# Spreading the bias rows from SBUF by eight transfers instead of by way of memory, in an eight-core decoder layer

## The chip, the cores and the metric

The kernel runs on the eight cores of one Trainium2 chip. Every core computes its own 64 of the 512 tokens and nothing is exchanged between cores. The metric is the device time in microseconds (us) of the slowest core.

## The reference, cut to what matters

One decoder layer: a pooling mixer and a block-sparse attention (512 tokens, so at most two key blocks of 256, and top 3 takes whatever is past) share one input projection and one output projection. A squared-ReLU MLP follows. The part that this case is about is the relative-position bias that is added to the attention logits.

```python
def t5_bucket(dist):
    n = jnp.maximum(dist, 0)
    max_exact = NUM_BUCKETS // 2                       # 16
    n_safe = jnp.maximum(n, max_exact).astype(jnp.float32)
    large = max_exact + (jnp.log(n_safe / max_exact) / math.log(MAX_DISTANCE / max_exact)
                         * (NUM_BUCKETS - max_exact)).astype(jnp.int32)
    return jnp.where(n < max_exact, n, jnp.minimum(large, NUM_BUCKETS - 1))
...
s_own = (jnp.einsum('bhcd,bhnd->bhcn', q_c, k_own) * scale
         + bias_table[:, t5_bucket(dist_own)][None])
s_own = jnp.where(dist_own >= 0, s_own, -jnp.inf)
...
for i in range(DEPTH):
    h = rmsnorm(x, g_mix_pre[i])
    z = h @ w_in[i]                                    # 1024 x 2048: u, q, k, v
    y_pool = rmsnorm(pool_mixer(u, w_pool[i], pool_scale[i]), g_pool_out[i])
    y_attn = rmsnorm(moba_attention(q, k, v, rel_bias), g_attn_out[i])
    x = x + rmsnorm(concat([y_pool, y_attn]) @ w_out[i], g_mix_post[i])
    h = rmsnorm(x, g_mlp_pre[i])
    ff = jnp.square(jax.nn.relu(h @ w_up[i])) @ w_down[i]
    x = x + rmsnorm(ff, g_mlp_post[i])
```

## The kernel before, in words

Each engine has its own hand-written list of instructions; semaphores order them. The order is what the code says, there is no scheduler.

The input rows come first (four transfers into `x_tok`), and are turned and scaled into `hT`. The input weights `w_in` arrive as eight row chunks of 1 MB, one transfer each. ScalarE (ACT) turns each chunk into a rounded half-precision part (`in_hi`, line 408) and VectorE (DVE) into the remainder (`in_lo`, line 567). TensorE (PE) multiplies with three passes for each chunk: keys at line 747, values at line 775, queries at line 757 and the pooled columns at line 765. The first four of sixteen 1 MB chunks of `w_up` (the first factor of the MLP) are split in the same way, ahead of their use: `up_hi` on ACT, line 434, and `up_lo` on DVE, line 592. So ACT's list holds, after the last `in_hi`: `up_hi` 0 to 3, the core's own rows `x_own` (line 459), `up_hi` 4 to 7, and only then the copy of the queries out of PSUM (line 466, `q_tok`), for which PE waits before it turns them (line 876). DVE's list holds `up_lo` 0 to 3, four shuffles that spread gain rows over the partitions (line 572, the mask's row first), two more operations on these rows (lines 632 and 634), `up_lo` 4 to 7, and the copies of the turned queries into `q_blocks` (line 644).

All large loads are issued by SyncE (SP) into one queue (q1), in the order `x`, `w_in`, `w_up` 0 and 1, small gain rows, `pool_m`, `wp`, `w_up` 2 and 3, `w_out`, the rest of `w_up`, `w_down`. GpSimd (POOL) issues transfers into a queue of its own (q0), only those that carry the bias.

The bias. A core's 64 queries see the 192 nearest keys (`NEAR`) with a bias that varies with distance, and for all keys further off with a constant, taken out of the table beforehand. Along a diagonal of scores the distance is the same, so one row of 255 numbers holds all the biases of one head. PE makes these rows for eight heads with one product (line 856), DVE copies them out of PSUM into `diag_row`, eight partitions of the tile `mgg` (line 624), and sets `diag_copied`. POOL then spreads them: partition i of the tile `bias` wants the 192 numbers of a head's row that begin at number i, for 64 partitions i, two heads side by side in the partitions (0 to 63 and 64 to 127) and four pairs behind each other. POOL adds the mask's row (line 376) as soon as both the rows and the shuffle of the mask are there, and DVE adds the bias to the scores (line 579).

Of the kernel before, what the change touches and what calls it, by code (L numbers as in the profile page):

```python
# [5 lines left out]
F32 = mybir.dt.float32  # L6
# [9 lines left out]
TOK = SEQ // CORES  # L16
# [9 lines left out]
NPAIR = 4  # L26
NHEAD = 2 * NPAIR
# [5 lines left out]
NEAR = 192  # L33
FAR = SEQ - NEAR
SPAN = 256
# [34 lines left out]
def hybrid_layer(nc, x, x_own_in, w_in, w_pool, rel_bias, w_out, w_up, w_down, gains, bucket_rows, pool_matrix, out):  # L70
    ctx = ExitStack()
    with ctx:
        def sb(name, shape, dt=F32):
            return ctx.enter_context(nc.sbuf_tensor(name, shape, dt))

        def sem(name):
            return ctx.enter_context(nc.semaphore(name))
# [8 lines left out]
        bias = sb("bias", [P, NPAIR, NEAR])  # L86
# [40 lines left out]
        onehot, diag_row = mgg[0:BUCKETS + 1, 0:SPAN], mgg[0:NHEAD, SPAN:2 * SPAN]  # L127
# [12 lines left out]

        psum = ctx.enter_context(nc.psum_tensor("psum", [P, 8, HALF], F32))
        bank = [psum[:, i, :] for i in range(8)]
        rows_dram = nc.dram_tensor("diag_rows_dram", (NHEAD, SPAN), F32, kind="Internal").ap()

        x_in = [sem(f"x_in{t}") for t in range(NT)]
        w_in_in = [sem(f"w_in_in{c}") for c in range(N_IN)]
        w_out_in = [sem(f"w_out_in{i}") for i in range(N_OUT)]
        w_up_in = [sem(f"w_up_in{n}") for n in range(N_UP)]
        w_down_in = [[sem(f"w_down_in{n}_{j}") for j in range(1 if n < N_DOWN - 2 else 2)] for n in range(N_DOWN)]
        gain_in, post_in, table_in, pool_in, own_copied, rows_out, bias_in, y_stored = (  # L150
            sem(n) for n in ("gain_in", "post_in", "table_in", "pool_in", "own_copied", "rows_out", "bias_in", "y_stored"))
        consts, pool_step, dve_step = sem("consts"), sem("pool_step"), sem("dve_step")
        gT_mm, gT_ready, row_ready = sem("gT_mm"), sem("gT_ready"), sem("row_ready")
        rows_clear = sem("rows_clear")
# [172 lines left out]
        def _(pool):  # L327
            steps = [0]

            def link(ins):  # L330
                steps[0] += 1
                ins.then_inc(pool_step, 1)
                pool.wait_ge(pool_step, steps[0])
# [28 lines left out]
                nc.gpsimd.tensor_tensor(r_x[:, t:t + 1], shifted[:, t:t + 1], nhalf, ALU.pow).then_inc(rx_ready, 1)  # L362

            pool.wait_ge(diag_copied, 1)
            pool.dma_start(rows_dram, diag_row).then_inc(rows_out, 16)
            link(nc.gpsimd.memset(q_blocks[:], 0.0))
            pool.sem_inc(consts, 1)
            pool.wait_ge(rows_out, 16)
            for h in range(2):
                pool.dma_start(bias[h * TOK:(h + 1) * TOK, :, :],  # L370
                               bass.AP(rows_dram.tensor, h * SPAN,
                                       [[1, TOK], [2 * SPAN, NPAIR], [1, NEAR]])).then_inc(bias_in, 16)
            pool.wait_ge(bias_in, 32)
            pool.wait_ge(row_ready, 1)
            for p in range(NPAIR):
                nc.gpsimd.tensor_tensor(bias[:, p, :], bias[:, p, :], rows[:, R_MASK, FAR:],
# [679 lines left out]
```

## Time and profile before

| what | value |
|---|---|
| median of 2 runs | 169.42 us (169.33 to 169.51) |
| the profiled execution's own time | 169.91 us |
| its span on the slowest core, core 1 | 167.8 us |
| spans of the eight cores | 166.2 to 167.8 us |
| PE busy, of the span | 157.0 us (94%) |
| DVE, ACT, POOL busy | 62.4, 60.2, 14.3 us |
| data moved by a core | 49.45 MB, mean 295 GB/s |

The span runs from the first to the last instruction of the slowest core. The profiled execution took 2.1 us more than its span and 0.5 us more than the median of the runs. Times of instructions below are counted from the start of the span.

### The profile page before, as it was taken

The page shows a single profiled execution, that of the slowest core. Times are in us where ns is not written, and L with a number is a line of the kernel's source. Part 1 is how long each engine was busy: PE and PEld are TensorE (multiplying, and loading weights), DVE is VectorE, ACT ScalarE, POOL GpSimd, SP SyncE. Part 2 cuts the span into 40 slices and gives each one's busy share as a digit, 9 for nine tenths or more (in the row PEclk, how much of TensorE's full clock was granted, in tenths as well). Part 3 has the DMA queues.
Part 4 walks back from the last instruction along what each step waited for, and adds up shares of the span by engine and source line. Part 5 has one row for each costly group of instructions (what it writes and reads, how often), then busy time and mean ns, then how long its engine had stood idle before and what let it go on. Part 6 is the DMA issues. An engine that isn't in the chain of part 4 may idle for free.

```text
span 167.8 us, 2146 instructions; the slowest of 8 cores (166.2 to 167.8 us)
## 1 busy us (share of the span) xinstructions
PE 157.0 (94%) x869; PEld 73.9 (44%) x869; DVE 62.4 (37%) x103; ACT 60.2 (36%) x91; POOL 14.3 (9%) x41
## 2 busy tenths in 40 slices
PE   6798799999999999999999899999999999999970
PEld 6797334444444465465537443333333433333310
DVE  4039999975599648931105600000000000000012
ACT  3466997545676954432021300140116500000020
POOL 5413020300023000020011001000000000000000
PEclk9999999999999999999999998888888888888886
DMA  4999999989999999999999999999999999960002
GB/s 130 243 309 338 334 336 353 352 268 341 307 354 349 324 328 360 322 340 348 340 338 359 332 326 332 320 348 350 336 348 344 336 334 353 343 222 31 0 0 63
DMA packets 9089, 49.45 MB, mean 295 GB/s; under 512 B 1023, under 2 KB 1672, under 8 KB 4472
## 3 DMA queue, kind: packets, MB, share of 16 engines
q1 hardware_dynamic: 8840, 48.79, 86.8%
q0 software_dynamic: 160, 0.40, 1.0%
q8 instruction: 7, 0.11, 0.3%
q10 hardware_dynamic: 80, 0.13, 0.2%
q14 instruction: 2, 0.02, 0.1%
HBM read 49.05 MB, written 0.27 MB: 294 GB/s over the span
## 4 chain that ended last, share of the span: by engine, by line
PE 84%; DVE 5%; DMA 3%; ACT 3%; issue 2%; POOL 1%; DVEq 0%; ACTq 0%
PE psum L969 20%; PE psum L936 15%; PE psum L747 13%; PE psum L775 12%; PE psum L765 4%; PE psum L834 4%; DMA x_tok<-in_x_dram 3%; PE psum L947 3%; PE psum L757 2%; PE psum L787 2%; ACT hidden L395 2%; PE psum L738 2%; PE psum L959 2%; DVE hT L562 1%; PE psum L731 1%
## 5 line engine op out<-in xcount | busy, mean ns | idle before, releaser
L969 PE MATMUL psum<-weights,aT 128*64 128x512 f32 x112 | 29.8, 700 | 0.0
L775 PE MATMUL psum<-weights,hT 128*128 128x512 f16 x96 | 22.4, 379 | 0.6 <-DVE weights L567 0.6
L747 PE MATMUL psum<-hT,weights 128*128 128x512 f16 x96 | 22.0, 379 | 0.4 <-DVE weights L567 0.4
L711 DVE TENSOR_TENSOR mgg<-psum,rows 128x256 f32<-128x256 f32 x1 | 0.4, 424 | 57.7 <-ACT hidden L437 57.7
L567 DVE SCALAR_TENSOR_TENSOR weights<-weights,stat 128x512 f16<-128x512 f32 (+2 forms) x17 | 19.9, 1213 | 2.8 <-ACT weights L408 2.6
L408 ACT ACTIVATE weights<-weights,stat 128x512 f16<-128x512 f32 (+2 forms) x17 | 17.5, 1089 | 4.8 <-DMA weights<-in_w_in_dram 4.8
L969 PEld LDWEIGHTS psum<-weights,aT 128*64 128x64 f32 x112 | 9.0, 157 | 19.8 <-issue 19.8
L936 PE MATMUL psum<-weights,aT 128*64 128x512 f32 x64 | 17.5, 698 | 0.0
L747 PEld LDWEIGHTS psum<-hT,weights 128*128 128x128 f16 x96 | 9.2, 98 | 12.0 <-DVE hT L562 0.9
L775 PEld LDWEIGHTS psum<-weights,hT 128*128 128x128 f16 x96 | 9.3, 99 | 11.2 <-issue 0.8
L738 PE MATMUL psum<-ident 128*128 128x128 f32 x64 | 9.8, 315 | 1.6 <-POOLq L341 1.6
L437 ACT ACTIVATE hidden<-psum 128x512 f32<-128x512 f32 x1 | 0.6, 597 | 27.5 <-PE psum L969 27.5
L738 PEld LDWEIGHTS psum<-ident 128*128 128x128 f32 x64 | 9.0, 226 | 2.4 <-POOLq L341 1.6
L731 PE MATMUL psum<-diag,x_tok 128*128 128x128 f32 x64 | 7.9, 280 | 1.7 <-DVE diag L547 1.7
L936 PEld LDWEIGHTS psum<-weights,aT 128*64 128x64 f32 x64 | 4.9, 154 | 9.7 <-issue 9.6
L731 PEld LDWEIGHTS psum<-diag,x_tok 128*128 128x128 f32 x64 | 7.4, 192 | 2.2 <-DVE diag L547 2.1
L516 ACT ACTIVATE aT<-psum 128x512 f32<-128x512 f32 x4 | 2.3, 597 | 15.5 <-PE psum L959 15.5
L434 ACT ACTIVATE weights<-weights 128x1024 f16<-128x1024 f32 x6 | 6.1, 1051 | 4.2 <-DMA weights<-in_w_up_dram 3.0
L510 ACT ACTIVATE hidden<-psum,stat 128x512 f32<-128x512 f32 x4 | 2.7, 678 | 13.4 <-PE psum L936 13.4
L592 DVE SCALAR_TENSOR_TENSOR weights<-weights 128x1024 f16<-128x1024 f32 x6 | 7.1, 1221 | 1.1 <-ACT weights L434 1.1
L834 PE MATMUL psum<-weights,yT 128*64 128x512 f32 x32 | 7.2, 594 | 0.0
L381 POOL TENSOR_TENSOR stat<-stat 128x1 f32<-128x1 f32 x5 | 2.8, 552 | 50.4 <-DVE stat L597 50.4
(141 smaller groups left out, 157.3 us busy)
## 6 DMA issues: line engine op xcount, KB each, us to landing
weights<-in_w_down_dram SPq DMA_DIRECT2D x14, 1024.0 KB, 27.9
weights<-in_w_up_dram SPq DMA_DIRECT2D x12, 1024.0 KB, 22.1
weights<-in_w_in_dram SPq DMA_DIRECT2D x8, 1024.0 KB, 18.3
weights<-in_w_out_dram SPq DMA_DIRECT2D x4, 1024.0 KB, 22.7
x_tok<-in_x_dram SPq DMA_DIRECT2D x4, 512.0 KB, 7.3
hT<-in_w_up_dram SPq DMA_DIRECT2D x2, 1024.0 KB, 20.7
x_tok<-in_w_up_dram SPq DMA_DIRECT2D x2, 1024.0 KB, 20.8
hT<-in_w_down_dram SPq DMA_DIRECT2D x4, 512.0 KB, 24.8
```

The costliest lines, as they stand in the source:

```text
L408: nc.scalar.activation(in_split(c, part, 0), place(c)[:, in_columns(part)], ACT.Copy, scale=g_ws[:, c:c + 1]).then_inc(in_hi_done, 1)
L434: nc.scalar.activation(up_split(m, 0), up_raw(m), ACT.Copy, scale=WS).then_inc(up_hi_done, 1)
L567: nc.vector.scalar_tensor_tensor(out=in_split(c, part, 1), in0=place(c)[:, in_columns(part)], scalar=g_ws[:, c:c + 1], in1=in_split(c, par ...
L592: nc.vector.scalar_tensor_tensor(out=up_split(m, 1), in0=up_raw(m), scalar=WS, in1=up_split(m, 0), op0=ALU.mult, op1=ALU.subtract).then_in ...
L731: ins = nc.tensor.matmul(x_bank(t, c // 4)[:, c % 4, :], x_tok[:, t, c * P:(c + 1) * P], diag[:, t, :], start=True, stop=True)
L738: nc.tensor.matmul(to[:, 0:P], ident[:], ident[:], start=True, stop=True)
L747: ins = nc.tensor.matmul(score_bank(p), w_uqk[:, c, w, 2 * HALF + p * P:2 * HALF + (p + 1) * P], hT[:, :, a, c, :], start=c == 0 and n == ...
L765: ins = nc.tensor.matmul(u_bank[0:REACH, :], hT[:, NT - 1, a, c, P - REACH:], w_uqk[:, c, w, 0:HALF], start=c == 0 and n == 0, stop=c == K ...
L775: ins = nc.tensor.matmul(v_bank(t), hT[:, t, a, c, :], w_v[:, c, w, :], start=c == 0 and n == 0, stop=c == KC - 1 and n == 2)
L834: ins = nc.tensor.matmul(to[h * TOK:(h + 1) * TOK, :], yT[:, c, :], place(OUT_PLACE[c // 2])[:, at:at + HALF], start=c % NG == 0, stop=c % ...
L936: ins = nc.tensor.matmul(to[h * TOK:(h + 1) * TOK, :], h2T[:, c, :], place(UP_PLACE[n])[:, at:at + HALF], start=c == 0, stop=c == KC - 1)
L969: ins = nc.tensor.matmul(ff_bank[h * TOK:(h + 1) * TOK, :], aT[:, f, :], place(DOWN_PLACE[n])[:, at:at + HALF], start=f == 0, stop=f == NF ...
```

## The change

The buffer in memory, the write to it and the two loads from it are gone. POOL issues eight transfers instead, straight from `diag_row` in SBUF to `bias` in SBUF. Transfer n reads partition n of `diag_row`: 64 windows of 192 numbers (768 bytes), each begun one number after the one before, and writes them to 64 partitions of `bias`. Together they carry the same 8 x 64 x 768 bytes = 393 KB as the two loads did. POOL waits for all eight before it adds the mask, and its clearing of `q_blocks` stands behind the eight issues instead of between the write and the loads.

```diff
-        rows_dram = nc.dram_tensor("diag_rows_dram", (NHEAD, SPAN), F32, kind="Internal").ap()
...
             pool.wait_ge(diag_copied, 1)
-            pool.dma_start(rows_dram, diag_row).then_inc(rows_out, 16)
+
+            for n in range(NHEAD):
+                head = diag_row[n:n + 1, 0:NEAR]
+                pool.dma_start(bias[n % 2 * TOK:(n % 2 + 1) * TOK, n // 2, :],
+                               bass.AP(head.tensor, head.offset, [head.ap[0], [1, TOK], [1, NEAR]])).then_inc(bias_in, 16)
             link(nc.gpsimd.memset(q_blocks[:], 0.0))
             pool.sem_inc(consts, 1)
-            pool.wait_ge(rows_out, 16)
-            for h in range(2):
-                pool.dma_start(bias[h * TOK:(h + 1) * TOK, :, :],
-                               bass.AP(rows_dram.tensor, h * SPAN,
-                                       [[1, TOK], [2 * SPAN, NPAIR], [1, NEAR]])).then_inc(bias_in, 16)
-            pool.wait_ge(bias_in, 32)
+            pool.wait_ge(bias_in, NHEAD * 16)
             pool.wait_ge(row_ready, 1)
```

POOL's instructions around the bias, before, from the last step on the input rows on:

```order
L362 TENSOR_TENSOR stat<-stat 128x1
L365 DMA diag_rows_dram<-mgg 8x256
L366 MEMSET q_blocks 128x512
L370 DMA bias<-diag_rows_dram 64x4x192 x2
L376 TENSOR_TENSOR bias<-bias,rows 128x192 x4
L381 TENSOR_TENSOR stat<-stat 128x1 x5
```

The same place of POOL's list with the change (lines are two or fewer lower, since lines went):

```order
L361 TENSOR_TENSOR stat<-stat 128x1
L367 DMA bias<-mgg 64x1x192 x8
L369 MEMSET q_blocks 128x512
L374 TENSOR_TENSOR bias<-bias,rows 128x192 x4
L379 TENSOR_TENSOR stat<-stat 128x1 x5
```

One write and two loads became eight transfers from `mgg` (the tile that holds `diag_row`), and the memset now stands behind them all. The lists of PE, DVE, ACT and SP are the same as before.

## Rows read from the trace of the kernel before

**Rows 1.** The page: busy times of PE; the span in 40 slices.

```profile
PE 157.0 (94%) x869; PEld 73.9 (44%) x869; DVE 62.4 (37%) x103; ACT 60.2 (36%) x91; POOL 14.3 (9%) x41
...
PE   6798799999999999999999899999999999999970
...
DMA  4999999989999999999999999999999999960002
```

**Rows 2.** The chain that ended last, in order: start, us, what.

```profile
20.11 2.75 PE psum L747 x12
...
50.24 2.59 PE psum L747 x12
...
55.34 0.45 PE psum L757 x6
...
56.56 2.59 PE psum L747 x12
59.16 0.22 PE psum L876 x2
59.37 1.29 PE psum L775 x6
60.67 0.84 PE psum L883 x8
61.51 3.49 PE psum L787 x8
```

**Rows 3.** Timeline of POOL: start, us, engine, line, what, [idle before and its releaser].

```profile
24.14 0.74 POOL L365 DMA_DIRECT2D diag_rows_dram<-mgg  x1 [9.50 <-DVE mgg L624]
24.88 0.55 POOL L366 MEMSET q_blocks<- 128x512 f32 x1
30.64 1.28 POOL L370 DMA_DIRECT2D bias<-diag_rows_dram  x2 [5.21 <-DMA diag_rows_dram<-mgg]
49.49 2.24 POOL L376 TENSOR_TENSOR bias<-bias,rows 128x192 f32<-128x192 f32 x4 [17.58 <-DVE rows L572]
```

**Rows 4.** Line 370, the two loads, from issue to landing.

```profile
DMA to landing us min/median/max: 8.8/9.6/10.4
```

**Rows 5.** Timeline of ACT, 30 to 57 us.

```profile
30.20 2.19 ACT L408 ACTIVATE weights<-weights,stat 128x1536 f16<-128x1536 f32 x2 [0.79 <-DMA weights<-in_w_in_dram]
33.29 2.19 ACT L408 ACTIVATE weights<-weights,stat 128x1536 f16<-128x1536 f32 x2 [0.90 <-DMA weights<-in_w_in_dram]
37.60 2.19 ACT L408 ACTIVATE weights<-weights,stat 128x1536 f16<-128x1536 f32 x2 [2.12 <-DMA weights<-in_w_in_dram]
...
45.24 2.00 ACT L434 ACTIVATE weights<-weights 128x1024 f16<-128x1024 f32 x2 [1.43 <-DMA weights<-in_w_up_dram]
...
50.87 2.00 ACT L434 ACTIVATE weights<-weights 128x1024 f16<-128x1024 f32 x2 [1.57 <-DMA weights<-in_w_up_dram]
53.97 2.19 ACT L434 ACTIVATE weights<-weights 128x1024 f16<-128x1024 f32 x2 [1.10 <-DVE weights L592]
56.07 0.37 ACT L466 ACTIVATE mixed<-psum 128x256 f32<-128x256 f32 x1
```

**Rows 6.** Timeline of DVE, 46 to 63 us.

```profile
46.32 2.36 DVE L592 SCALAR_TENSOR_TENSOR weights<-weights 128x1024 f16<-128x1024 f32 x2 [1.07 <-ACT weights L434]
...
52.66 4.76 DVE L592 SCALAR_TENSOR_TENSOR weights<-weights 128x1024 f16<-128x1024 f32 x4
59.41 1.25 DVE L644 COPY q_blocks<-psum 64x128 f32<-64x128 f32 x4 [1.99 <-PE psum L876]
...
62.97 0.36 DVE L579 TENSOR_TENSOR psum<-psum,bias 128x192 f32<-128x192 f32 x1
```

**Rows 7.** DMA queues, 100 to 120 us: packets, MB, share of 16 engines.

```profile
q1 hardware_dynamic: 921, 6.70, 99.6%
```

**Rows 8.** DMA queues, 35 to 41.2 us.

```profile
DMA packets 323, 1.79 MB, mean 288 GB/s; under 512 B 58, under 2 KB 58, under 8 KB 154
...
q1 hardware_dynamic: 194, 1.38, 66.1%
q0 software_dynamic: 128, 0.39, 25.1%
```

**Rows 9.** DMA queues, 35.4 to 37.4 us.

```profile
DMA packets 78, 0.41 MB, mean 205 GB/s; under 512 B 10, under 2 KB 10, under 8 KB 47
...
q0 software_dynamic: 37, 0.16, 39.0%
q1 hardware_dynamic: 41, 0.25, 34.6%
```

**Rows 10.** DMA queues, 165.8 to 167.8 us: the two stores of the output.

```profile
q1 hardware_dynamic: 79, 0.13, 33.5%
q10 hardware_dynamic: 80, 0.13, 17.2%
```

**Rows 11.** Two stretches: us, busy PE, PEld, DVE, ACT, POOL, clock, DMA share, GB/s.

```profile
28.00:34.00 6.00, 6.00 (x36) 2.65 (x34) 5.86 (x6) 4.31 (x5) 1.28 (x2) 1.00 1.02 348
35.00:41.00 6.00, 6.00 (x33) 2.71 (x32) 4.18 (x4) 2.67 (x3) 0.00 (x0) 1.00 0.91 283
```

More of the change, by code:

```diff
@@ L149, in hybrid_layer @@
         w_down_in = [[sem(f"w_down_in{n}_{j}") for j in range(1 if n < N_DOWN - 2 else 2)] for n in range(N_DOWN)]
-        gain_in, post_in, table_in, pool_in, own_copied, rows_out, bias_in, y_stored = (
-            sem(n) for n in ("gain_in", "post_in", "table_in", "pool_in", "own_copied", "rows_out", "bias_in", "y_stored"))
+        gain_in, post_in, table_in, pool_in, own_copied, bias_in, y_stored = (
+            sem(n) for n in ("gain_in", "post_in", "table_in", "pool_in", "own_copied", "bias_in", "y_stored"))
         consts, pool_step, dve_step = sem("consts"), sem("pool_step"), sem("dve_step")
```

## The prediction, made before the changed kernel was run

> **What bounds the kernel now.** Read the busy times and the slices first. PE is busy 157.0 of 167.8 us, and its digit is 9 in nearly every slice; the DMA line is just as full up to slice 36 [rows 1]. Two resources look full, so the next view has to say which one sets the end. The chain in order of time runs on PE from 20.11 us on, piece after piece without a wait [rows 2], up to the score stage and beyond. The loads are a full queue, but one that runs ahead of PE. What matters for this change is how far ahead.
>
> Then follow the bias. POOL issues the write at 24.14 us, the two loads at 30.64, and adds the mask at 49.49 [rows 3]. The last load lands 10.4 us after its issue at the latest [rows 4], so at 41.0. POOL's add did not wait for it but for DVE's shuffle of the mask's row (the bracket behind the row of line 376). DVE first needs the biased rows at 62.97 [rows 6]. The four adds take 2.24 us, so the bias rows could land at about 60 us before anyone on the way to the end noticed. They have 19 us in hand. The way to memory and back that the change removes is hidden twice over, and **an earlier bias is worth nothing**.
>
> Last, the slack of the weight stream. The tightest place is ACT's list. A chunk of w_up lands and lets ACT start at 45.24. DVE follows at 46.32, spreads the gain rows, and comes to the next remainders at 52.66 [rows 6]. ACT waits for these (1.10 us, releaser DVE) and starts at 53.97, which puts the copy of the queries at 56.07 to 56.44 [rows 5]. PE wants it at 59.16 [rows 2]. So the stream has **2.7 us of slack** there (59.16 less 56.44), and everything later than that is PE's wait, one for one. Earlier chunks have more. The chunks at 33.29 and 37.60 need up to 4 us of ACT and DVE behind them and are used at 50.24 and 55.34 [rows 5, 2], a slack of over 12 us each.
>
> **The change part by part.** The write and the two loads go. On POOL that takes away 0.74 and 1.28 us of issue [rows 3], and from queue q0 0.39 MB of loads and 8 KB of write.
>
> Eight issues come in. Two took 1.28 us and one 0.74 [rows 3], so eight take 5.1 to 5.9 us, from 24.14 to about 30. The memset of q_blocks moves behind them, from 24.88 to about 30. DVE needs it at 59.41 [rows 6]; 29 us of other work hide it. Nothing else stands on POOL's list until 49.49. Cost: nothing. Without that cover it would be 5 us on POOL.
>
> The bytes are the question. The same 393 KB (8 x 64 x 768 bytes) now go from SBUF to SBUF through the same 16 DMA engines that carry the weights. What differs is the source: each transfer reads a single partition, with all 16 engines at once. No row of before shows that, so it has to be bounded.
>
> The lower bound is the loads of before. Their source is also a small place that all engines read, 8 KB in memory, and they were through within 6.2 us (35 to 41.2) [rows 8]. They already cost something. Queue q1 moved 1.38 MB in these 6.2 us. At the 335 GB/s of an undisturbed stretch, 6.70 MB in 20 us [rows 7], it would have moved 2.08 MB. So the stream lost 0.70 MB, or **2.1 us**, which falls away with the change whatever takes its place. The stretch view says the same, 283 GB/s against 348 [rows 11]. If SBUF as a source costs what memory did, the two cancel and the change costs nothing.
>
> The upper bound takes one partition to serve all 16 engines together no faster than a single engine draws. The row of an engine that reads SBUF is the second store: 0.13 MB in 17.2% of 16 x 2.0 us, 5.5 us of engine time, so 23.8 GB/s [rows 10]. At that pace 393 KB take **16.5 us**. With the 20.9 GB/s of an engine in the weight stream (335/16) [rows 7] it would be 18.8 us. The loads' issue at 30.64 and their bytes behind 35 [rows 3, 8] put some 4.7 us between issue and first byte, so the eight would run from about 29 to 45 us.
>
> What the weights get meanwhile is read from the rows in which both queues run. In 35.4 to 37.4 us, where the loads were at their slowest, the shares are 39.0% and 34.6%, together 74%, at 205 GB/s [rows 9]. Engines that carry a slow q0 packet carry nothing else, and part of their time no packet at all. So the queues take turns, and a slow packet holds up the fast queue. Over the whole 6.2 us, 128 packets of q0 are 96 with data and 32 that raise a semaphore (two transfers, 16 engines), and q1 moved 1.38 MB beside them: 14.4 KB for each data packet [rows 8]. The eight transfers are 128 portions (8 x 16 engines), so some 1.84 MB of weights pass in 16.5 us, where 5.53 MB would have (16.5 x 335). Lost: 3.69 MB, **11.0 us** of the stream.
>
> The sum. The stream is later by 11.0 less 2.1, 8.9 us, at 45.24 and behind it. The slack takes 2.7. PE waits **6.2 us** ahead of line 876, which nothing behind it can give back, since PE is full from there to the end [rows 1]. DVE's four remainders (52.66 to 57.42, [rows 6]) shift by the same 8.9 and the copies of line 644 still end when PE wants them, at 61.51 in the old times [rows 2]. Bias rows at 45 us remain far from 60. The profiled execution, 167.8 us of span and 2.1 around it, becomes 176.1. It stood 0.5 us above the median of 169.42, so the forecast is **175.6 us**.
>
> Why the upper bound and not the lower: the lower one's row spreads its reads over 8 KB of memory, and had packets slow enough to leave a quarter of the engines' time empty even so [rows 9]; the new source is narrower, 1 KB in one partition at a time.
>
> A page's rule bears on this. The Trainium skill, SBUF — State Buffer, section "Door 1: The DMA port swizzle", says that transfers reach SBUF by ports that each serve eight partitions, and that one confined to partitions 0 to 3 got 27.6 GB/s. No row here shows such a transfer. By that figure the eight take 14.2 us as an estimate, the stream loses 8.7 us instead of 11.0, and the time is 173.4 us. This rule speaks against the change, like the upper bound, and is close to it in price.
>
> **The rivals.**
>
> *Cancelling.* SBUF answers 16 engines on one partition as fast as memory did or faster, and the 0.39 MB cost the stream 1 to 4 us instead of 11. For it speaks that the second store drew 0.13 MB from SBUF with no sign of a queue (17.2% against 33.5% for the first, the same bytes [rows 10]). Against it: those stores read 64 partitions each, not one, and the first shows twice the time for the same bytes. The stream is then less than 2.7 us later, PE waits for nothing: **169.4 us**, no change.
>
> *Half held.* The reads are slow, but an engine lets more weight packets by than in rows 8, or the partitions overlap. The stream is 3 to 6 us late, PE waits 0.3 to 3.3 us: **171 us**. Against it: in rows 9 it was the other way round.
>
> *Worse turns.* With the turns of rows 9 (0.25 MB beside 37 packets, 6.8 KB each) 0.87 MB pass; the loss is 13.9 us and PE waits 9.1: **178.5 us**. This is the upper part of my own case.
>
> *Faster.* It would need a wait on the bias, on POOL or on loads in PE's chain. There is none behind 20.11 us [rows 2]. The 2.1 us of stream that come free only widen a slack. **169.4 us** or a trifle below; a gain of over 2% has no place to come from.
>
> *The bias itself late.* The eight would have to take over 30 us, 13 GB/s, before DVE waited at 62.97. PE would then already be waiting for the weights.
>
> **How the numbers follow.** Slow and held, 172.9 to 178.5 us, likeliest 175.6: 0.56. Cancelling: 0.36. Half held: 0.06, most of it within 2%. Faster: 0.02. A measurement of this kernel can tell about 2% (3.4 us) from no change. That gives 0.02 for faster, 0.41 within 2%, 0.57 slower. To hold 8 in 10 the range has to reach both large cases, so it goes from 168.9, the no-change case with its scatter, to 178.7, just beyond the worse turns.
>
> **What the profile after would show.** For my case: queue q0 with packets from about 29 to 45 us, DMA GB/s well under 200 in slices 7 to 10, ACT's starts of rows 5 later by 8 to 9 us from 45.24 on, a wait of about 6 us on PE at line 876's successor with ACT's line 466 as releaser, and all that follows shifted by that. POOL's mask add would still follow DVE's shuffle. For the cancelling case: q0 done by 36 us, GB/s in the 200s at worst, and the chain on PE unbroken. The forecast is wrong if one partition feeds 16 engines at much over 24 GB/s, or if the engines pass weights while a slow read is open. It is too low if PE's clock, 1.00 up to that point [rows 11], falls after a wait that long.

## The result, and the profile after

| | before | with the change |
|---|---|---|
| median | 169.71 us (10 runs, 169.33 to 169.93) | 170.76 us (11 runs, 170.06 to 182.99) |
| ratio to before | | 1.0071, 95% interval 1.0050 to 1.0092 |
| the profiled execution's own time | 169.91 us | 169.51 us |
| its span, slowest core | 167.8 us, core 1 | 167.7 us, core 3 |

The changed kernel is slower by 1.2 us (0.7%), where 6.2 were forecast. The 170.76 lies in the range given, 168.9 to 178.7. That is well within 2%, but the interval keeps clear of 1. Ratios, here and below, leave disturbed runs out, so a median can stand apart from its ratio.

The profiled execution was shorter than any of the eleven timed runs of the changed kernel, so the 1.2 us do not show in its span. They have to be looked for core by core. First the page of after, the lines that answer to [rows 1, 10]:

```profile
PE 158.0 (94%) x869; PEld 75.1 (45%) x869; DVE 62.4 (37%) x103; ACT 59.6 (36%) x91; POOL 16.6 (10%) x46
...
DMA  4998999999999999999999999999999999981002
GB/s 135 250 309 276 358 336 352 228 303 398 319 324 330 325 352 352 346 344 336 344 352 350 338 328 338 319 319 332 334 342 352 344 332 359 330 281 67 0 0 63
...
q1 hardware_dynamic: 8840, 48.79, 86.1%
q0 software_dynamic: 256, 0.39, 2.3%
```

One slice is marked, the eighth (29 to 34 us): 228 GB/s. The forecast had four slices well under 200. Queue q0 took 2.3% of 16 engines' span. That is 61 us of engine time for 128 packets of data, 0.48 us each. At the forecast's pace of 23.8 GB/s for all 16 together it would have been near 16.5 x 16 = 264 us.

The stretches that answer to [rows 11] (us, busy PE, PEld, DVE, ACT, POOL, clock, DMA share, GB/s):

```profile
28.00:34.00 6.00, 6.00 (x37) 2.57 (x35) 3.93 (x5) 4.03 (x4) 0.90 (x2) 1.00 1.02 271
35.00:41.00 6.00, 6.00 (x33) 2.67 (x31) 3.08 (x4) 2.51 (x3) 0.00 (x0) 1.00 1.00 349
```

The dip has moved forward: 271 against 348 in the first stretch, 349 against 283 in the second. So the dip of the two loads went away as forecast, and another one came.

The queues while the eight are under way, 28 to 33 us, against [rows 8]:

```profile
DMA packets 255, 1.23 MB, mean 246 GB/s; under 512 B 67, under 2 KB 67, under 8 KB 128
...
q1 hardware_dynamic: 143, 1.04, 54.8%
q0 software_dynamic: 112, 0.19, 45.7%
```

and at their slowest, 29 to 31.5 us, against [rows 9]:

```profile
q0 software_dynamic: 69, 0.11, 67.1%
q1 hardware_dynamic: 64, 0.43, 45.5%
```

In these 2.5 us q0 holds two thirds of the engines' time for 0.11 MB: 44 GB/s for all engines together. So the source is slow. But q1 still moves 0.43 MB beside it, 172 GB/s.

POOL's timeline, which answers to [rows 3] (start, us, engine, line, what, [idle before and its releaser]), and the landing of its transfers [rows 4]:

```profile
24.03 4.34 POOL L367 DMA_DIRECT2D bias<-mgg  x8 [9.50 <-DVE mgg L622]
...
50.38 2.24 POOL L374 TENSOR_TENSOR bias<-bias,rows 128x192 f32<-128x192 f32 x4 [21.48 <-DVE rows L570]
...
DMA to landing us min/median/max: 6.0/9.0/12.3
```

The last transfer lands at about 40 us. The mask add still follows DVE's shuffle, and has nothing to do with the bias's arrival.

ACT's timeline against [rows 5]:

```profile
46.11 2.07 ACT L432 ACTIVATE weights<-weights 128x1024 f16<-128x1024 f32 x2 [0.83 <-DMA weights<-in_w_up_dram]
...
53.05 2.00 ACT L432 ACTIVATE weights<-weights 128x1024 f16<-128x1024 f32 x2 [2.81 <-DMA weights<-in_w_up_dram]
56.15 2.00 ACT L432 ACTIVATE weights<-weights 128x1024 f16<-128x1024 f32 x2 [1.10 <-DMA weights<-in_w_up_dram]
58.06 0.36 ACT L464 ACTIVATE mixed<-psum 128x256 f32<-128x256 f32 x1
```

The copy of the queries starts at 58.06 instead of 56.07. The releaser ahead of the last chunk has changed from DVE to the load. The chain on PE, against [rows 2], is still unbroken here:

```profile
56.45 2.59 PE psum L745 x12
59.04 0.22 PE psum L874 x2
59.26 1.29 PE psum L773 x6
60.56 0.84 PE psum L881 x8
```

The copy ends at 58.42 and PE comes at 59.04, so this core, the slowest (core 3), has 0.6 us of slack left. In the kernel before it had 1.9 (copy at 56.56, PE at 58.82). On core 1 none is left. ACT's copy and PE's next step there, in the same execution:

```profile
60.42 0.36 ACT L464 ACTIVATE mixed<-psum 128x256 f32<-128x256 f32 x1
...
60.84 0.44 PE L874 MATMUL psum<-reverse,mixed 128*128 128x128 f32 x2 [1.90 <-ACT mixed L464]
```

This is the wait that the prediction described, with the releaser it named, 1.9 us long instead of 6.2, and on some cores only: core 4 has 0.7, the others none. On cores 2 and 7 PE starts 0.06 us behind the end of the copy, so there the slack is just used up.

The last view is PE's waits on core 1, and the cores' spans with their granted clocks:

```profile
PE psum L967 <- DMA weights<-in_w_down_dram: 3.0, 3, 1.4
PE psum L874 <- ACT mixed L464: 1.9, 1, 1.9
```

```profile
core 0: 160.8 us, clock 0.993
core 1: 163.1 us, clock 0.998
core 2: 167.1 us, clock 0.923
core 3: 167.7 us, clock 0.918
core 4: 162.4 us, clock 0.995
core 5: 161.4 us, clock 0.994
core 6: 166.7 us, clock 0.924
core 7: 167.4 us, clock 0.926
```

There are two kinds of cores. On 0, 1, 4 and 5 the granted clock stays at 1.00 (2.4 GHz) nearly to the end. PE gets ahead of the loads and waits 2.5 to 3.0 us for the last chunks of w_down: there the stream sets the end. On 2, 3, 6 and 7 the clock falls to 0.81 at 100 to 103 us, PE is the slower one from there on, and no such wait exists. In the profiled execution of before all eight cores were of the second kind (mean clocks 0.918 to 0.926), so that the first kind of end could not be seen in it.

The slowest core sets the time, and in this comparison it was always one of the second kind: leaving out the run of 182.99 us, the longest core of each run of the changed kernel has a mean clock of 0.917 to 0.928, while the cores that kept the clock were through in 160.5 to 164.1 us. The 1.2 us were thus lost on cores whose clock falls.

### The profile page after: what moved, and what is told of

Read it like the earlier page. It is cut to its first block, busy times and chain, and to the rows that moved or that the text cites. A ratio compares the mean times of both kernels' runs of the same rounds, so it can differ in the third digit from the quotient of the medians.

```text
span 167.7 us, 2151 instructions; the slowest of 8 cores (160.8 to 167.7 us)
## 1 busy us (share of the span) xinstructions
PE 158.0 (94%) x869; PEld 75.1 (45%) x869; DVE 62.4 (37%) x103; ACT 59.6 (36%) x91; POOL 16.6 (10%) x46
## 4 chain that ended last, share of the span: by engine, by line
PE 88%; DVE 5%; issue 2%; ACT 2%; POOL 1%; POOLq 0%; ACTq 0%; DVEq 0%
PE psum L967 20%; PE psum L934 15%; PE psum L745 13%; PE psum L773 12%; PE psum L736 6%; PE psum L763 4%; PE psum L832 4%; PE psum L945 3%; PE psum L755 2%; PE psum L785 2%; PE psum L957 2%; DVE hT L560 1%; ACT hidden L393 1%; PE psum L729 1%; PE psum L805 1%
## 5 line engine op out<-in xcount | busy, mean ns | idle before, releaser
L736 PE MATMUL psum<-ident 128*128 128x128 f32 x64 | 10.9, 341 | 1.6 <-POOLq L340 1.6
L736 PEld LDWEIGHTS psum<-ident 128*128 128x128 f32 x64 | 10.2, 250 | 2.4 <-POOLq L340 1.6
L508 ACT ACTIVATE hidden<-psum,stat 128x512 f32<-128x512 f32 x4 | 2.7, 679 | 13.4 <-PE psum L934 13.4
(140 smaller groups left out, 159.1 us busy)
```

Source lines behind the costliest of these rows:

```text
L736: nc.tensor.matmul(to[:, 0:P], ident[:], ident[:], start=True, stop=True)
```

## One measure for all runs

The q1 bytes that pass between 28 and 53 us tell how much of the weight stream a variant costs ahead of the critical chunks. The row of core 0, first before, then after, then with no transfers at all:

```profile
q1 hardware_dynamic: 1744, 7.67, 90.2%
```

```profile
q1 hardware_dynamic: 1674, 7.27, 79.4%
```

```profile
q1 hardware_dynamic: 1887, 8.26, 98.1%
```

The mean over the eight cores, and what it is in us at 335 GB/s [rows 7] against the kernel without transfers:

| kernel | source of the 393 KB | q1, MB | stream lost, us |
|---|---|---|---|
| no_transfers | none (bias cleared) | 8.29 | 0 |
| src_apart | partitions 0, 4, ..., 28 | 7.92 | 1.1 |
| src_32apart | partitions 0, 32, 64, 96 | 7.86 | 1.3 |
| src_64rows | 64 partitions | 7.85 | 1.3 |
| rows_apart, rows_apart_late | partitions 0, 4, ..., 28 | 7.80, 7.79 | 1.5, 1.5 |
| before, before_split_late | 8 KB of memory | 7.69, 7.60 | 1.8, 2.1 |
| after, after_again, after_third | partitions 0 to 7 | 7.29, 7.17, 7.03 | 3.0, 3.3, 3.8 |
| copy_early, split_late | partitions 0 to 7 | 7.18, 7.15 | 3.3, 3.4 |
| src_0to7 | partitions 0 to 7 | 7.07 | 3.6 |
| src_one | partition 0 | 6.38 | 5.7 |
| src_0to3 | partitions 0 to 3 | 6.17 | 6.3 |
| twice | partitions 0 to 7, 786 KB | 6.39 | 5.7 |

393 KB at 335 GB/s are 1.2 us, so the best three sources cost no more than their bytes. Before costs 0.6 us or more on top of that, the changed kernel about 2, one group of four partitions 4.5 to 5. The stream with the change is behind by 1.2 to 2.0 us net. The changed kernel alone scatters from 3.0 to 3.8, so differences of less than about 0.8 us between two rows mean little. The kernels ran on several chips, whose times differ by more than the effects, so times are compared only with the runs of before on the same chip.

## The experiments on the source

**The changed kernel again**, on two other chips, as it is.

> The changed kernel once more, on the chip of the runs beside it. Both theories expect what was measured: 1.005 to 1.009 of the kernel before. What is to be seen: ACT's copy of the queries (line 464) at 57.8 to 60.5 us by core instead of 56.1, and on the cores where it comes later than PE's turn of the queries a wait of up to 2 us on PE there.

> The changed kernel on the chip of the runs beside it, as their measure: 1.005 to 1.013 of the kernel before, nearer the upper end where most cores keep the clock at 1.00 to the end.

Measured: 166.7 against 164.47 us, ratio 1.0113 (1.0071 to 1.0155), and 168.07 against 166.34 us, ratio 1.0099 (1.0064 to 1.0135). On both chips nearly all cores kept a mean clock of about 0.99. The waits on the queries' copy come and go by core: 0.3 to 2.0 us on five cores of the first, 0.6 to 2.5 us on all eight of the second. The waits for w_down are on nearly every core, 2.5 to 4.5 and 0.8 to 5.2 us. Three of these cores show something more: right behind a wait of 2.0 to 2.4 us for the queries' copy, PE's granted clock stood at 0.50 (1.2 GHz) for 3.4 to 6.8 us. Core 6 of after_third is one:

```profile
PE psum L874 <- ACT mixed L464: 2.0, 1, 2.0
PE psum L967 <- DMA weights<-in_w_down_dram: 0.8, 1, 0.8
```

```profile
61.00:68.00 7.00, 7.00 (x19) 3.95 (x17) 3.14 (x9) 2.90 (x7) 0.00 (x0) 0.51 1.02 338
```

This core lost the 2.0 us and, as an estimate from half the clock over 6.8 us, another 3.4, and still had the shortest span of the eight (164.3 us), while core 1, with a wait of 1.0 and no such stretch, waited 5.1 us for w_down and took 164.7. What PE loses early is waited less for w_down: the stream sets these cores' end. Other waits of 2.3 to 2.5 us were not followed by a lower clock. The loss of the first comparison, 0.7%, repeats at 1.0 to 1.1%, here on cores that keep the clock.

**No transfers.** The bias is cleared instead, so it is missing from the scores.

```diff
-            for n in range(NHEAD):
...
-                pool.dma_start(bias[n % 2 * TOK:(n % 2 + 1) * TOK, n // 2, :],
...
+            nc.gpsimd.memset(bias[:], 0.0)
```

> The changed kernel without the eight transfers; POOL clears the tile of the bias instead, so the near keys get no bias from their distance (this part of the computation is left out). It gives the floor: no bytes of the bias in the queues at all. Theory one: the stream is about 2 us earlier than in the kernel before and 4 to 6 us earlier than in the changed one, ACT's copy of the queries waits for PE, and the time is that of the kernel before, ratio 0.998 to 1.001, since PE never waited there. Rival (the time around the score stage also counts the bias): 0.99 or less.

Measured: 162.48 against 164.47 us, ratio 0.9873 (0.9839 to 0.9907), which is 2.1 us less. The expectation said no change, by the prediction's own reason that a stream which comes earlier only widens a slack. It missed. The 2.1 us are just what the prediction had worked out as the cost of before's loads to the stream, and all of it was time. PE's longest waits for the last chunks are 1.5 us at the most, where nearly all cores of after_again had 2.5 to 4.5; the slowest core, core 3, has

```profile
PE psum L963 <- DMA weights<-in_w_down_dram: 0.8, 1, 0.8
```

**A wide source.** A cleared tile `still` is the source, 64 partitions for each transfer; the bias added is zero.

```diff
+        still = sb("still", [P, SPAN])
...
-                head = diag_row[n:n + 1, 0:NEAR]
...
-                               bass.AP(head.tensor, head.offset, [head.ap[0], [1, TOK], [1, NEAR]])).then_inc(bias_in, 16)
+                               still[n % 2 * TOK:(n % 2 + 1) * TOK, 0:NEAR]).then_inc(bias_in, 16)
```

> The changed kernel with other sources: each of the eight transfers reads 64 partitions of a tile that POOL has cleared, 768 bytes of each, instead of 64 windows of one partition (so the near keys get no bias from their distance; number, size, targets and queue of the transfers are the same). Theory one (16 engines that read one partition share its pace): all data packets of queue q0 take about 0.12 us, the eight are through by 32 us, the stream is about 2 us earlier than before, ratio 1.000. Rival (it is the number of small transfers that the queue has to take turns for, whatever they read): packets up to 1.7 us long and a dip to 200 GB/s as in the changed kernel, ratio 1.005 to 1.009.

Measured: ratio 0.9942 (0.9907 to 0.9978) to before. Number of transfers, bytes, destination and place are those of the change; only the source is wide. The page's row of q0, where after has 2.3%:

```profile
q0 software_dynamic: 256, 0.39, 0.8%
```

Its packets take 0.20 us at the most, and run from first to last 7.1 to 8.2 us. The expectation had them through by 32 us, where it was 35 to 36.5, and no gain. The extra time is the source's, not that of eight issues or of the destination.

**One partition for all, and eight that lie apart.** Also from the cleared tile:

```diff
-                head = diag_row[n:n + 1, 0:NEAR]
+                head = still[0:1, 0:NEAR]
```

```diff
-                head = diag_row[n:n + 1, 0:NEAR]
+                head = still[n * 4:n * 4 + 1, 0:NEAR]
```

> The changed kernel with all eight transfers reading partition 0 of a tile that POOL has cleared, 64 windows each (the near keys get no bias from their distance). Theory one (what engines share is the pace of the partition, or of the few beside it, that they read at the same moment): with one partition for all, the data packets of queue q0 average 0.64 us or more (0.64 in the changed kernel), they take 12 to 16 us from first to last instead of 12, and the stream loses 4 to 6 us; the time is that of the changed kernel or up to 2 us more. Rival (the target side or the turns set it, not the source): the same 12 us and the same time.

> The changed kernel with the eight transfers reading partitions 0, 4, 8 to 28 of a tile that POOL has cleared instead of 0 to 7 (the near keys get no bias from their distance). If the pace is shared among neighbouring partitions, engines that have drifted to the next transfer no longer meet: the data packets of queue q0 average 0.3 to 0.5 us instead of 0.64, they are through in 9 to 11 us instead of 12, and the ratio falls to 1.003 to 1.007. Rival (the pace is that of a single partition, or the engines stay in step): as in the changed kernel.

Measured: 168.45 and 166.77 us, before 167.02; the runs give no ratio, so what follows rests on the traces. From one partition the packets of q0 run from first to last 13.1 to 13.7 us, 29 GB/s, 0.93 us each in the mean, and three of four take over 0.3 us. From partitions four apart they run 6.7 to 8.0 us with none over 0.21 us, as short as from the wide source. These transfers too read 64 overlapping windows of one partition each, so neither the overlap nor the single partition is what slows them. The stretch 28 to 34 and 35 to 41 us, first of the one, then of the other:

```profile
28.00:34.00 6.00, 6.00 (x28) 2.52 (x27) 3.82 (x4) 2.40 (x3) 0.71 (x2) 0.81 1.06 222
35.00:41.00 6.00, 6.00 (x29) 2.52 (x27) 2.48 (x2) 0.98 (x2) 0.00 (x0) 0.81 0.96 187
```

```profile
28.00:34.00 6.00, 6.00 (x28) 2.51 (x27) 3.51 (x4) 3.71 (x4) 0.76 (x2) 0.81 1.01 330
35.00:41.00 6.00, 6.00 (x29) 2.52 (x27) 4.43 (x5) 4.21 (x4) 0.00 (x0) 0.81 1.01 362
```

The first is near what was forecast for the change itself: 222 and 187 GB/s up to 41 us. That it costs only 1.4 us here fits PE's own lateness on this chip. Its granted clock is 0.81 in these rows, where it was 1.00 in [rows 11], so it comes to the queries' copy later: in src_apart the copy, at 59.63, waits 3.3 us for PE. Even so src_one has PE waiting for it on three cores, 0.4 to 1.4 us.

**Which partitions share a pace.** The source again in the cleared tile, at partitions 0 to 7 (a control), 0 to 3, and 0, 32, 64, 96:

```diff
-                head = diag_row[n:n + 1, 0:NEAR]
+                head = still[n:n + 1, 0:NEAR]
```

```diff
+                at = n % 4
+                head = still[at:at + 1, 0:NEAR]
```

```diff
+                at = n % 4 * 32
+                head = still[at:at + 1, 0:NEAR]
```

> A look at the changed kernel with sources in partitions 0 to 7 of a tile that POOL has cleared instead of the rows that DVE has just written (the near keys get no bias from their distance). The control for the other kernels that read this tile: queue q0 as in the changed kernel, some half of its data packets over 0.3 us, 11 to 13 us from first to last, 0.5 to 0.7 us a packet on average.

> A look at the changed kernel with sources in partitions 0 to 3 of a cleared tile, each read by two transfers (no bias from distance). If partitions 0 to 3 form one neighbourhood that shares a pace of some 29 GB/s, it behaves as the run in which all eight read partition 0: 13 to 14 us from the first to the last data packet, 0.9 us a packet, stream loss 6 us. If each partition has a pace of its own: 0.5 us a packet or less, and no more than 12 us.

> A look at the changed kernel with sources in partitions 0, 32, 64 and 96 of a cleared tile, each read by two transfers (no bias from distance). If distance alone frees the transfers from each other, 32 apart does as 4 apart did: no packet over 0.2 us and 7 us in all. If 0 and 32 share a port, and 64 and 96 another, transfers 0 and 1, then 2 and 3 meet: packets over 0.3 us again, 8 to 12 us in all.

Measured, from the packets of q0 in one trace each: 11.7 to 12.6 us for 0 to 7, like the changed kernel's 11.0 to 12.8; 14.0 to 15.0 us for 0 to 3, no shorter than from one partition; 8.9 to 9.8 us for 0, 32, 64, 96, with 8 to 24% of the packets over 0.3 us. So the pace, 393 KB in 13.4 to 14.5 us or 27 to 29 GB/s, belongs to a group of four partitions, not to one. Partitions 0 to 7 lie in two such groups. Rows four apart lie in eight and are no slower than the wide source; those 32 apart meet in part.

The Trainium skill, SBUF — State Buffer, section "Door 1: The DMA port swizzle", puts partitions 0 to 3 and 32 to 35 on one port, 4 to 7 on another, and gives 27.6 GB/s for transfers confined to 0 to 3. The runs agree: 27 to 29 GB/s for partitions 0 to 3 as a source, and relief by 4 to 7. The slow packets of the source 32 apart fit a shared port too, but do not prove it: in that kernel each partition was also read by two transfers.

**Twice.** The eight transfers are made, awaited, and made once more.

```diff
+            for again in range(2):
...
+                pool.wait_ge(bias_in, (again + 1) * NHEAD * 16)
```

> The changed kernel with the eight transfers made twice, the second eight after the first have landed; nothing is left out. Theory (the time lost is what the stream loses, once the slack is used): the second eight run from about 41 to 53 us and cost the stream another 3.6 us. All of that delays w_up 2 and 3 and so the copy of the queries: 3 to 4 us more than the changed kernel, ratio 1.028 to 1.038. Rival (the loss is bounded, since the stream catches up afterwards): 1.015 or less.

Measured: 175.09 us in the median of seven runs against 169.31 before. Four took 174.3 to 175.7, one 185.8, and two 167.9. In those two the mean clock stayed at 0.96 or more on all cores, where in every run of before it fell to 0.92 on some; they alone make up the ratio, 0.9910 (0.9863 to 0.9957), which therefore compares unlike cores. Like with like: cores whose mean clock lies below 0.93 took 171.3 to 173.8 us (166.2 to 167.6 before), apart from the two runs above 185 us, and cores above it 163.0 to 167.2 (159.1 to 163.3 before). Each kind is 4 to 6 us later, as far as single executions can say.

In the trace PE's wait for the queries' copy is on all eight cores, 2.2 to 4.4 us, and on all eight it is followed by 3.4 to 10.3 us at a granted clock of 0.50. Core 0's ACT, its wait, and the stretch behind it:

```profile
57.38 2.00 ACT L433 ACTIVATE weights<-weights 128x1024 f16<-128x1024 f32 x2 [3.83 <-DMA weights<-in_w_up_dram]
...
62.28 0.36 ACT L465 ACTIVATE mixed<-psum 128x256 f32<-128x256 f32 x1
```

```profile
PE psum L875 <- ACT mixed L465: 3.5, 1, 3.5
```

```profile
62.00:65.00 3.00, 2.30 (x7) 1.14 (x8) 2.94 (x5) 3.00 (x8) 2.73 (x2) 0.51 0.99 302
```

The copy starts at 61.7 us in the mean of the cores. It was 56.8 before and, in the three traces of the changed kernel, 58.6, 58.9 and 60.2. The first eight move it by 1.8 to 3.4 us, of which the slack of before takes up 1.6 in the mean of the cores; the second eight move it further, and that is wait. On cores 0 to 3, whose clock later falls as it did before, the waits are 2.9 to 4.0 us, and 3.4 us at half the clock cost another 1.7 as an estimate: 5.0 together in the mean, and their spans, 171.3 to 172.4 us, are 5.0 longer than such cores of before. This is the prediction's last caution, that its sum is too low if the clock falls after a long wait.

## The experiments on the place that waits

**The copy of the queries ahead of two pieces of w_up**, with the change otherwise as it is:

```diff
-            for m in range(4, 2 * EARLY):
-                up_hi(m)
+            up_hi(4)
+            up_hi(5)
...
+            up_hi(6)
+            up_hi(7)
```

> The changed kernel with ACT's copy of the queries moved ahead of the last two rounded halves (up_hi 6 and 7), nothing left out. Theory one (the eight transfers delay the weight stream by 2 to 4 us more than the loads did, and what reaches the end is only what exceeds the slack of 2.7 us ahead of this copy): ACT reaches the copy some 2.2 us earlier, the wait on PE at line 874 goes on every core, and the time returns to that of the kernel before, ratio 0.999 to 1.003. Rival (the loss arises elsewhere, in late loads of w_down or in POOL's longer list): the ratio stays at 1.007.

Measured: 169.5 us in the median, ratio 1.0116 (1.0069 to 1.0164). It missed. PE's wait on the queries' copy is gone, but two waits stand in its place on core 1, and the rest is at the end:

```profile
PE psum L969 <- DMA weights<-in_w_down_dram: 3.5, 3, 1.2
PE psum L883 <- ACT mix L468: 1.3, 1, 1.3
PE psum L787 <- DVE q_blocks L644: 1.0, 1, 1.0
```

The pooled columns' copy (line 468) still stood behind the same pieces. And with the clock at 0.99 the late stream shows again at w_down, whatever is mended ahead of it.

**The two pieces moved behind the softmax**, both ACT's and DVE's halves, once with the change and once with before's transfers:

```diff
-            for m in range(4, 2 * EARLY):
+            for m in range(4, 6):
                 up_hi(m)
...
             probs_turned(1)
+            for m in range(6, 2 * EARLY):
+                up_hi(m)
```

> The changed kernel with the last two of the eight early splits of w_up (up_hi and up_lo 6 and 7) moved behind the softmax on ACT and DVE, nothing left out. It takes 4.4 us of work and the wait on w_up 3 out from between the stream and the copies of the queries and pooled columns. Theory: where a core's clock falls to 0.81 (span about 168 us) the copy comes in time, the wait on PE at the turn of the queries is gone, and such cores are back at the 167 us of the kernel before; where the clock stays at 1.00 the end is set by the last loads of w_down, and the ratio stays at 1.009 to 1.013. Rival (the wait is not what the cores with the lower clock lose by): both stay.

> The kernel before with the same late splits as the run beside it. PE did not wait there, so both theories expect ratio 0.998 to 1.002 in either state of the clock; more than that would show that the move has a price of its own.

Measured: 166.69 us (166.48 to 167.06) and 166.98, against 167.02. The chip's clocks were mixed, 0.94 and 0.96, and no ratio is given. With the change, ACT's copy now waits for PE on six cores, and not the other way round; the slowest core:

```profile
60.16 0.38 ACT L464 ACTIVATE mixed<-psum 128x256 f32<-128x256 f32 x1 [4.38 <-PE psum L759]
```

So the missed slack is cured by the order of ACT's list: there are now 4.4 us of it on this core. In time this shows little, because PE came late on this chip anyway (src_apart's copy had 3.3 us without any move). The changed kernel itself did not run on it, so how much of the loss the move takes back stays open. That it takes nothing back with before's transfers (166.98 against 167.02) fits a slack that was never overrun.

**The rows four partitions apart**, complete. POOL spreads the table's eight columns to 32, four of each, so that PE's product leaves head n in partitions 4n to 4n+3, and transfer n reads partition 4n:

```diff
+            pool.wait_ge(table_in, 32)
+            nc.gpsimd.tensor_copy(wide_tab.rearrange("p (n r) -> p n r", r=4),
+                                  rel_tab.unsqueeze(2).broadcast_to([BUCKETS + 1, NHEAD, 4])).then_inc(wide_ready, 1)
...
-                head = diag_row[n:n + 1, 0:NEAR]
+                head = diag_row[4 * n:4 * n + 1, 0:NEAR]
...
-            nc.tensor.matmul(bank[4][0:NHEAD, 0:SPAN], rel_tab, onehot, start=True, stop=True).then_inc(diag_mm, 1)
+            pe.wait_ge(wide_ready, 1)
+            nc.tensor.matmul(bank[4][0:4 * NHEAD, 0:SPAN], wide_tab, onehot, start=True, stop=True).then_inc(diag_mm, 1)
```

> The changed kernel with the eight rows four partitions apart: POOL writes the table with each head's column four times, PE's product then puts head n's row into partitions 4n to 4n+3 (32 output rows instead of 8), and transfer n reads partition 4n. Nothing is left out. Theory (engines share the pace of a neighbourhood of partitions, and the run from a cleared tile with sources 4 apart shows that 4 is far enough): no data packet of queue q0 over 0.2 us, all eight through in 7 us, the stream loses 1.2 us instead of 3.6 and instead of 2.1 in the kernel before. Where the clock stays at 1.00 and the last loads set the end: ratio 0.993 to 0.997. Where the clock falls and PE sets it: 0.998 to 1.001. Rival (the real rows, written by DVE just before, behave otherwise than the cleared tile): as the changed kernel, 1.005 or more.

> The kernel with rows four partitions apart and the last two early splits of w_up moved behind the softmax. Nothing is left out. The second move frees a slack that nobody overruns any more, so the theory expects the time of the kernel with rows apart alone, within 0.002. Rival (what the splits delay still matters on some cores): 0.002 to 0.005 less.

Measured: 165.12 against before's 166.34 and the changed kernel's 168.07 us on the same chip. The ratio to before is 0.9932 (0.9912 to 0.9952). It beats both. With the two pieces of w_up moved as well: ratio 0.9926 (0.9896 to 0.9957), the same. Once the stream is not held, the slack needs no mending. Landing of the eight, and the stretches:

```profile
DMA to landing us min/median/max: 6.4/7.5/9.1
```

```profile
28.00:34.00 6.00, 6.00 (x36) 2.68 (x35) 3.81 (x5) 4.09 (x4) 0.77 (x2) 1.00 1.03 326
35.00:41.00 6.00, 6.00 (x33) 2.71 (x32) 4.42 (x5) 4.38 (x4) 0.00 (x0) 1.00 1.02 356
```

The dip is gone, and the copy of the queries starts at 55.6 to 57.2 us, on no core late.

## Why the prediction was right or wrong

**Right in its mechanism, up to the wait.** The rows in SBUF are slower to read than a spread source, an engine with such a packet carries no weights, the stream falls back, and PE waits for ACT's copy of the queries ahead of line 874. (Of both queues together 16 packets are open for over 70% of the time from 28 to 40 us, and hardly ever more than 17, with the eight transfers as in no_transfers. So a slow one does take the place of a weight packet.) That wait was found with the releaser named. The removed loads had cost the stream 2.1 us: no_transfers against before gives 1.8 in bytes and 2.1 in time. An earlier landing of the bias was worth nothing, and POOL's longer list, 4.34 us of issues instead of the 5.1 to 5.9 of the sum, was hidden.

**Wrong by size: the term "lost: 3.69 MB, 11.0 us of the stream".** In its place 3.0 to 3.8 us were lost. The term had two factors, and both failed the same way.

- *The eight take 16.5 us.* They took 11.0 to 12.8. The bound of 23.8 GB/s for one partition read by all was near (27 to 29 from src_one and src_0to3). But it was applied to all eight rows as if they shared it. Rows 4 to 7 lie in another group, and src_0to3, which keeps them in the first, takes 14.0 to 15.0 us. The prediction's estimate of 14.2 us, by the Trainium skill's 27.6 GB/s for partitions 0 to 3, made the same step: it is what src_0to3 measured, and not what rows 0 to 7 take.
- *1.84 MB of weights pass.* 2.76 to 3.03 MB passed in the first trace, some 23 KB for each of the 128 packets instead of 14.4. That factor came from [rows 8], where the slow packets were loads from memory and, at their slowest, left a quarter of the engines' time empty [rows 9]; beside the eight transfers next to none stays empty. Half of the packets here are fast (0.12 to 0.3 us) and hold nobody up. And while some engines are held, the others take over a part: from 28.5 to 39 us the full 8192-byte packets of the weights take 0.32 us in the mean, 25 GB/s for an engine, against 0.385 us and 21 GB/s in no_transfers from 28 to 41. A held engine thus costs the stream less than its share.

With the measured loss the prediction's own sum reads 3.4 less 1.8: the stream is 1.6 us late, less than the slack of 2.7, and PE would not wait at all. That would be the case called cancelling, 169.4 us. That 1.2 to 1.9 us were lost all the same comes from two more steps that were wrong.

The rival called half held gave 171 us, within 0.3 of the measured 170.76, and named both halves of what happened: engines that let more weight packets by, and partitions that overlap. It was given 0.06. Its time fits in part by luck, since it had the stream 3 to 6 us late, where 1.2 to 2.0 were measured.

**The slack was read on one core.** Core 1 had the most: copy at 56.07 and PE at 58.99 in the timeline. The copy started at 56.6 to 57.0 on the seven others and PE's step at 58.3 to 59.0. Core 6 of before has the least, 1.0 us from the copy's end to PE:

```profile
56.91 0.37 ACT L466 ACTIVATE mixed<-psum 128x256 f32<-128x256 f32 x1
...
58.27 0.38 PE L876 MATMUL psum<-reverse,mixed 128*128 128x128 f32 x2
```

The slowest core sets the time, so the slack that counts is the least one on the cores that end last. Where the copy overran it by 2 us or more, part of the waits also cost clock behind them (after_again, after_third, twice), a term that the sum had only as a caution.

**"The 2.1 us of stream that come free only widen a slack."** That may hold on cores whose clock falls to 0.81, where PE waits for no late load; no run tests it there. On a core that keeps 1.00 PE catches up with the loads and the last chunks of w_down set the end, so there each us of stream counts. The changes in time follow the stream there: no_transfers 1.8 us of stream less and 2.1 us of time less; after_again 1.5 more and 1.9 more; after_third 2.0 more and 1.7 more. rows_apart, at 0.3 less in this measure, gained 1.1, which the measure, with its scatter, does not explain in full. For the changed kernel the traces show it (cores 1 and 6 of after_third). There is no trace of before with the clock kept, so that its end is set by w_down there is an inference from these runs, not a row.

**Both kinds of core** lose, by different ways. On those that keep the clock the 1.6 us of stream count whole. The first comparison's 1.2 us were lost on those whose clock falls. There the late stream can only cost what exceeds the slack. Two of the four such cores in the profiled execution had just none left, and none waited; the longer executions have no trace. That the late copy made them longer is therefore not shown, but it fits twice, where cores of this kind wait 2.9 to 4.0 us.

The forecast's size and its chance of 0.57 for slower by over 2% both rested on the one term. The place, the releaser and the sign of the change were right.

## What to carry to other kernels

When a small transfer inside SBUF runs beside a full stream of weights, look at which partitions its source rows lie in: all engines on one group of four partitions share 27 to 29 GB/s and hold the stream up, and the same rows spaced four partitions apart cost only their bytes. Price a held engine by what the others can still draw and not by its share, and read a slack on every core. Before calling an earlier load worthless, ask on which cores the clock lets PE catch up with the loads. Where a wait of PE is forecast, look at the granted clock behind it as well: here waits of 2 us and more were often followed by 3 to 10 us at half the clock.

## What the runs showed that was not expected

- A group of four partitions, not one partition, paces a source read by 16 engines (src_one 13.1 to 13.7 us, src_0to3 14.0 to 15.0, four apart 6.7 to 8.0).
- A small source in memory is slow for many engines too: before's loads from 8 KB had packets of up to 1.8 us and cost 0.6 us above their bytes.
- With one kernel and one execution, cores 0, 1, 4 and 5 kept the clock at 1.00 and the four others fell to 0.81 after 100 to 103 us, and their spans stand 160.8 to 163.1 against 166.7 to 167.7 us. What bounds the kernel differs between them.
- A wait of PE in mid-kernel can be followed by a stretch at a granted clock of 0.50: on three of the sixteen cores of after_again and after_third (waits of 2.0 to 2.4 us), on five of src_0to3 (2.0 to 4.6) and on all eight of twice (2.2 to 4.4). No kernel without such a wait shows one there.
